# A context DeltaNet with its steps earlier and further apart in the call that retrieves experts, and its last scan step inside that call

## The chip, the cores and the metric

The kernel runs on one core of one Trainium2 chip. The metric is the device time of one execution, in microseconds (us). Engines are named as in the profile: PE is TensorE, DVE is VectorE, ACT is ScalarE, POOL is GpSimd, and SP is the queue that issues plain DMA.

## The reference

The model has two layers over 256 latent tokens (x) and 256 context tokens, of width 1024. Layer 0 mixes tokens by pooling, layer 1 by a bidirectional gated DeltaNet, and a PEER retrieval of experts follows in both. The context leaves after the DeltaNet of layer 1, where it only supplies the states from which the scans of x start.

```python
def delta_mixer(hx, hc, ...):            # layer 1
    qx, kx, vx, zx, gx, bx = dn_project(hx, ...)   # h @ w_in, conv of 5 taps, silu, l2norm
    qc, kc, vc, zc, gc, bc = dn_project(hc, ...)   # the context
    _, sc_f = gated_delta_chunk(qc, kc, vc, bc[0], gc[0], s0)           # context, forward
    ox_f, _ = gated_delta_chunk(qx, kx, vx, bx[0], gx[0], sc_f)         # x starts from it
    ...                                                                 # and both backward
def gated_delta_chunk(...):              # chunks of 64 tokens
    t_inv = inverse(eye + strict_lower(beta k k^T * decay))
    u, w, kg = t_inv @ (beta v), t_inv @ (beta k exp(g)), k exp(g_last - g)
    for each chunk i:                    # the scan
        v_new = u_i - w_i @ s
        s = s * exp(g_last_i) + kg_i^T @ v_new
def peer(h, ...):                        # per token: 8 heads x 16 experts
    y = sum over the 128 picks e of gate_e * gelu(u_tab[e] . h) * v_tab[e]
```

## The kernel before

Three calls of `sparse_peer` retrieve experts: g = 0 for the context in layer 0, g = 1 for x in layer 0, g = 2 for x in layer 1. A call has 256 picks. One pick serves 128 tokens (picks 0 to 127 the first half of the tokens, 128 to 255 the second): POOL gathers 128 rows of 8 KB, one for each token, into one of six slots (L2102). DVE makes the dot with the token (L1616), ACT the gelu (L828) and a diagonal matrix (L834), and PE adds the scaled row into PSUM with four matmuls (L2533): banks `pY[0]` and `pY[1]` in the first half, `pY[2]` and `pY[3]` in the second. A slot is free once PE has used it (`row_used`), and only then does POOL issue the gather six picks later.

Each engine runs its own program in order and meets the others at semaphores. Between the picks of x's call (g = 1), `context_step(i)` of each engine does a small piece of the context's DeltaNet: all engines have the same numbers for a step, the pick after which it comes. The order is:

- From pick 38, every `KV_STEP` = 5 picks, one of the 16 blocks of weights for k and v: ACT casts its high part, POOL subtracts for the low part (L2073), PE multiplies (24 matmuls), ACT and DVE do the five taps of the convolution.
- At picks 115 to 125, sums of the logs of decay and of the squares of k, and small tables of them on DVE.
- From `PREP` = 133, the preparation: PE transposes k and v in four banks (`c_banks`, that is `pY[0]`, `pY[1]`, `pG[0]`, `pG[1]`), ACT copies them out; the arguments of the decay and k k^T go into the same banks, and ACT takes exponentials at picks 133 and 149. These are picks at which ACT also loads the table of the exponential for the softmax of the next head (`gate_exp`, L807, at each pick that is 5 modulo 16).
- From `LEVELS`, twice (once for each pair of chunks, 157 and 212), five levels of the triangular inverse, `LEVEL_STEP` = 6 picks apart. A level is 64 small matmuls, products on DVE, 64 small matmuls, copies on ACT, transposes on DVE (L1506, L1511).
- From `UW` (187, 241) w and u, and from `SCAN` (196, 250) the scan steps: `context_ws` and `context_ds` on PE, `context_vn` and `context_update` on DVE (L1564). POOL makes `c_KG` for the scan (L2088) at picks 170, 173, 212 and 215.
- From pick 207 the first half of x's own norm (`X_HALF`).

After the call, the second half of x's norm follows, and then 24 + 4 blocks of x's own projection (`conv_blocks`), with taps on DVE (L1782), and 30 products on DVE for the conditioning of layer 1 (`late_mod`, L1746). The low parts of these blocks come from POOL (L2114 for the first two, then L2121). The context's last scan step stands here:

```python
            x_gain()
            context_update(1, 0, 1)          # DVE, after the call
            ...
            context_vn(1, 1)                 # DVE; PE: context_ws(1, 1) ahead of the blocks
            ...                              # PE: context_ds(1, 1, ..) behind blocks 0 and 2
            context_update(1, 1, 0); ...; context_update(1, 1, 1)   # among late_mod and taps
            ...
            pool.wait_ge(ws_mm, 8)           # POOL, ahead of the second low part (L2114)
            pool.wait_ge(normed, 6)
```

Behind the last matmul of the call, the work comes in this order: PE turns the second half of the tokens (L2283), DVE adds them to x (L1245), multiplies by the gain (L1268), scales by the inverse root (L1249, L1272), ACT takes the high part (L1008), DVE the low part (`x_rest`, L1278), and PE begins the blocks when all of it is there (L2265 to L2267).

Of the kernel before, what the change touches and what calls it, by code (L numbers as in the profile page):

```python
# [36 lines left out]
P = 128  # L37
# [58 lines left out]
X_HALF = {"turn": 207, "add": (210, 211), "square": 213, "mean": 216, "root": 217, "inverse": 221, "scale": 222, "shift": (233, 234), "high": 249, "low": 253}  # L96
# [10 lines left out]
def build(nc, a, out):  # L107
    ctx = ExitStack()
    with ctx:
# [243 lines left out]
        def scan_bank(q, d, last=False):  # L353
            return pG[d] if last else c_banks[2 * (1 - q) + d]

        def ws_bank(q, last=False):
            return pG[q] if last else c_banks[q]
# [104 lines left out]
        kk_mm = sem("kk_mm")  # L462
        tabs = sem("tabs")
# [186 lines left out]
        def _(act):  # L650
# [38 lines left out]
            def context_step(i):  # L689
# [25 lines left out]
                if i == 122:  # L715
# [4 lines left out]
                if i == PREP:  # L720
# [4 lines left out]
                for t in range(2):  # L725
                    if i == PREP + 2 + 3 * t:
                        act.wait_ge(trans_mm, 2 * t + 2)
                        for f in range(2):
                            s.copy(c_KT[:, t, 4 * f:4 * f + 4], c_banks[f].rearrange("p (h i) -> p h i", i=P)).then_inc(kt_sb, 1)
                        for f in range(2):  # L730
                            s.copy(c_VT[:, t, 4 * f:4 * f + 4], c_banks[2 + f].rearrange("p (h i) -> p h i", i=P)).then_inc(vt_sb, 1)
                if i == PREP + 16:
# [35 lines left out]
                for j in range(AHEAD):  # L768
                    if i == X_HALF["high"] + 2 + j:
# [381 lines left out]
        def _(ve):  # L1151
# [278 lines left out]
            def context_step(i):  # L1430
# [25 lines left out]
                if i == 124:  # L1456
                    key_tables(0)
                if i == 125:
# [13 lines left out]
                for b in range(2):  # L1472
                    if i == PREP + 8 + 4 * b:
                        ve.wait_ge(arg_mm, b + 1)
                        for d in range(2):
                            ins = v.tensor_tensor(direction(c_BE[b], d), by_head(c_banks[d]), c_bt[b][:, d].unsqueeze(2).to_broadcast([P, HEADS, CH]), ALU.subtract)
                        ins.then_inc(be1, 1)
                if i == PREP + 19:
                    ve.wait_ge(kk_mm, 2)
                    ve.wait_ge(be2, 4)  # L1480
                    for b in range(2):
                        for d in range(2):
                            ins = v.scalar_tensor_tensor(direction(c_BE[b], d), by_head(c_banks[2 * (1 - b) + d]), -1.0, direction(c_BE[b], d), ALU.mult, ALU.mult)
                    ch.mark(ins)
# [1443 lines left out]
```

## Time and profile before

| what | us |
|---|---|
| time, median of 3 runs (lowest to highest) | 2557.77 (2556.53 to 2559.01) |
| the profiled execution, its own time | 2572.24 |
| its span, first to last instruction | 2570.4 |
| x's call, from its first dot to its last matmul | 854.6 to 1564.4 |
| from there to the first matmul of x's blocks | 1564.4 to 1580.5 |
| x's blocks, until DVE goes on with the decay (L1406) | 1580.5 to 1663.8 |

Times of rows are counted from the start of the span. The profiled execution takes 14.5 us more than the median of the runs; all durations below are from it.

### The profile page before, as it was taken

The numbers are of one execution on the slowest core, as the hardware profiler recorded it, in microseconds if no ns is written. First come the engines' busy times: TensorE is split into PE (matmuls) and PEld (weight loads), VectorE is DVE, ScalarE is ACT, GpSimd is POOL, SyncE is SP. The second block draws the span as 40 slices with busy tenths as digits, with TensorE's granted clock in tenths as the row PEclk, the third lists the DMA queues.
The fourth block names the chain that finished last, engine by engine and source line by source line (L and its number), as shares of the span: only waits on it lengthen the run. The fifth ranks groups of instructions, "written<-read, shape, count | busy, mean of one in ns | idle before, by whom it ended". The sixth has DMA issues, their size and how long they took to land.

```text
span 2570.4 us, 33221 instructions
## 1 busy us (share of the span) xinstructions
PE 2167.2 (84%) x11048; PEld 1184.2 (46%) x11048; DVE 1903.3 (74%) x5186; ACT 1104.2 (43%) x3063; POOL 917.4 (36%) x860
## 2 busy tenths in 40 slices
PE   7789987787877789889889898998879977777777
PEld 4545542343433345445445456976755522232222
DVE  5667887877777686787888877956576767777674
ACT  5445544433434344554434443632344433343343
POOL 0033333333333434544443333721223333333332
PEclk8899999999999999999999999999989999999999
DMA  9499999999999999999999996810269999999997
GB/s 360 149 400 420 411 421 419 409 411 420 412 414 420 409 379 367 406 400 414 399 373 397 375 395 240 318 34 2 83 251 420 414 420 421 419 413 421 411 417 307
DMA packets 142534, 923.52 MB, mean 359 GB/s; under 512 B 16448, under 2 KB 16608, under 8 KB 43168
## 3 DMA queue, kind: packets, MB, share of 16 engines
q0 software_dynamic: 111696, 810.17, 77.2%
q1 hardware_dynamic: 30672, 111.31, 11.5%
q8 instruction: 84, 1.38, 0.2%
q14 instruction: 82, 0.67, 0.1%
HBM read 920.35 MB, written 1.06 MB: 358 GB/s over the span
## 4 chain that ended last, share of the span: by engine, by line
DMA 37%; PE 33%; DVE 16%; issue 7%; ACT 6%; POOL 2%; SPq 0%; POOLq 0%; DVEq 0%; ACTq 0%
DMA buf<-in_experts,buf 36%; PE pY L2533 18%; DVE buf L1616 7%; PE pY L2293 3%; POOL lo L2121 2%; PE pS L2293 1%; PE pG L2293 1%; ACT buf L834 1%; ACT buf L813 1%; PE pS L2265 1%; PE pS L2266 1%; PE pS L2267 1%; PE pY L2265 1%; PE pY L2266 1%; PE pY L2267 1%
## 5 line engine op out<-in xcount | busy, mean ns | idle before, releaser
L2533 PE MATMUL pY<-buf 128*128 128x512 f32 x3072 | 1478.4, 616 | 326.4 <-ACT buf L834 323.7
L2102 POOL DMA_INDIRECT buf<-in_experts,buf x768 | 756.7, 985 | 1303.9 <-PE pY L2533 1245.6
L2533 PEld LDWEIGHTS pY<-buf 128*128 128x128 f32 x3072 | 544.7, 191 | 1155.8 <-ACT buf L834 708.2
L1616 DVE SCALAR_TENSOR_TENSOR buf<-pS,buf 128x1024 f32<-128x1024 f32 x384 | 468.7, 1222 | 236.2 <-DMA buf<-in_experts,buf 233.3
L1616 DVE SCALAR_TENSOR_TENSOR buf<-pG,buf 128x1024 f32<-128x1024 f32 x384 | 468.6, 1223 | 220.9 <-DMA buf<-in_experts,buf 215.9
L828 ACT ACTIVATE buf<-buf 128x1 f32<-128x1 f32 x768 | 154.8, 202 | 1035.8 <-DVE buf L1616 1034.5
L834 ACT ACTIVATE buf<-buf 128x128 f32<-128x128 f32 x768 | 296.7, 386 | 0.1
L813 ACT ACTIVATE buf<-ident,buf 128x128 f32<-128x128 f32 x768 | 296.8, 386 | 0.0
L2265 PE MATMUL pY<-h_hi,hi 128*128 128x256 f32 x480 | 151.7, 316 | 8.8 <-DVE h_lo L1278 7.0
L2266 PE MATMUL pY<-h_lo,hi 128*128 128x256 f32 x480 | 136.8, 285 | 0.0
L2267 PE MATMUL pY<-h_hi,lo 128*128 128x256 f32 x480 | 136.7, 285 | 0.0
L2265 PE MATMUL pS<-h_hi,hi 128*128 128x256 f32 x352 | 112.8, 321 | 14.5 <-DVE lo L1339 6.3
L2121 POOL TENSOR_TENSOR lo<-raw,hi 128x1024 fp32r<-128x1024 f32 x32 | 76.2, 2396 | 109.5 <-ACT hi L684 109.5
L684 ACT CAST hi<-raw 128x1024 fp32r<-128x1024 f32 x104 | 107.2, 1035 | 5.5 <-DMA raw<-in_blocks 5.5
L2266 PE MATMUL pS<-h_lo,hi 128*128 128x256 f32 x352 | 102.1, 290 | 0.0
L2267 PE MATMUL pS<-h_hi,lo 128*128 128x256 f32 x352 | 102.1, 290 | 0.0
L2265 PEld LDWEIGHTS pY<-h_hi,hi 128*128 128x128 f32 x480 | 93.2, 194 | 18.7 <-issue 11.2
L2266 PEld LDWEIGHTS pY<-h_lo,hi 128*128 128x128 f32 x480 | 93.1, 194 | 8.2 <-issue 8.2
L2267 PEld LDWEIGHTS pY<-h_hi,lo 128*128 128x128 f32 x480 | 93.0, 194 | 0.0
L656 ACT ACT_TABLE_LOAD x64 | 82.1, 1283 | 1.1
L2265 PEld LDWEIGHTS pS<-h_hi,hi 128*128 128x128 f32 x352 | 70.4, 200 | 21.4 <-issue 15.0
L1339 DVE TENSOR_TENSOR lo<-raw,hi 128x1024 fp32r<-128x1024 f32 x56 | 68.0, 1221 | 7.5 <-ACT hi L684 7.4
(382 smaller groups left out, 2479.5 us busy)
## 6 DMA issues: line engine op xcount, KB each, us to landing
raw<-in_blocks SPq DMA_DIRECT2D x104, 512.0 KB, 7.3
buf<-in_mod_tiles SPq DMA_DIRECT2D x30, 512.0 KB, 5.3
g<-in_mod_tiles SPq DMA_DIRECT2D x26, 512.0 KB, 8.0
buf<-in_experts,buf POOLq DMA_INDIRECT x768, 10.5
raw<-in_mod_wT SPq DMA_DIRECT2D x20, 512.0 KB, 6.9
buf<-in_mod_wT SPq DMA_DIRECT2D x20, 512.0 KB, 8.1
buf<-in_window SPq DMA_DIRECT2D x2, 1024.0 KB, 11.9
buf<-in_keysT POOLq DMA_DIRECT2D x2, 1024.0 KB, 5.2
```

The costliest lines, as they stand in the source:

```text
L684: s.copy(hi[slot][:, :, :], raw[slot][:, :, :]).then_inc(hi_ready, 1)
L813: s.activation(gate_id[:, i % DIAG_RING], ident[:, :], ACT.Copy, scale=val[:, i:i + 1]).then_inc(gate_steps, 1)
L828: s.activation(acts[:, i:i + 1], dots[:, i:i + 1], ACT.Gelu).then_inc(gate_steps, 1)
L834: s.activation(diags[:, i % DIAG_RING], gate_id[:, i % DIAG_RING], ACT.Copy, scale=acts[:, i:i + 1]).then_inc(diag_ready, 1)
L1616: v.scalar_tensor_tensor(x, h_tok[NT * i // NPICK], 1.0, x, ALU.mult, ALU.mult, accum_out=dots[:, i:i + 1]).then_inc(dotted, 1)
L2102: g_.indirect_dma_start(rows_uv[n % ROW_RING].rearrange("p a d -> p (a d)"), None, table, bass.IndirectOffsetOnAxis(expert[:, i:i + 1].bit ...
L2121: g_.tensor_tensor(lo[slot][:, :, :], raw[slot][:, :, :], hi[slot][:, :, :].bitcast(F32), ALU.subtract).then_inc(lo_ready, 1)
L2265: t_.matmul(out, hi[slot][:, c, :], h_hi[:, c, :], start=(c == 0), stop=False)
L2266: t_.matmul(out, hi[slot][:, c, :], h_lo[:, c, :], start=False, stop=False)
L2267: mm = t_.matmul(out, lo[slot][:, c, :], h_hi[:, c, :], start=False, stop=(c == NC - 1))
L2293: return t_.matmul(o, l, x, start=start, stop=stop, skip_group_check=True)
L2533: mm = t_.matmul(pY[:, 2 * r + hf, :], diags[:, i % DIAG_RING], rows_uv[n % ROW_RING][:, 1, GRP * hf:GRP * hf + GRP], start=(k == 0), stop ...
```

## The change

The blocks of k and v come every 4 picks, not 5. The sums move from pick 115 to 99 (`SUMS`). The preparation moves from picks 133 to 155 to picks 108 to 128 (`TURN`, `ARG`, `KK`), and uses the two later banks, `pY[2]` and `pY[3]` (`prep_banks`), which the call's second half begins to fill at pick 128; k and v are therefore turned one after the other, with a copy between. ACT's exponentials of the preparation move to picks 108 and 121. PE's wait at pick 128 is for the last reading of the two banks (`kk_read`). The levels begin at picks 134 and 192, 7 picks apart. `c_KG` is made at picks 140, 143, 192 and 195. Of the scan, `context_update(1, 0, 1)` and all of the last step stand at picks 241 to 249 (`LAST`), in the same banks as the steps ahead of them. The wait of POOL for `normed` is gone. The cut diff:

```diff
-KV_STEP = 5
-PREP = 133
-LEVEL_STEP = 6
-LEVELS = (157, 212)
-UW = (187, 241)
-SCAN = (196, 250)
+KV_STEP = 4
+SUMS = 99
+TURN = 108
+ARG = (116, 118)
+KK = (120, 123)
+KG_PICK = (140, 192)
+LEVEL_STEP = 7
+LEVELS = (134, 192)
+UW = (167, 225)
+SCAN = (176, 234)
+LAST = 242
-X_HALF = {"turn": 207, "add": (210, 211), ..., "shift": (233, 234), "high": 249, "low": 253}
+X_HALF = {"turn": 187, "add": (190, 191), ..., "shift": (206, 207), "high": 240, "low": 243}
...
+        prep_banks = [pY[:, 2], pY[:, 3]]
# ACT
-                if i == 122:
+                if i == SUMS + 5:
                     act.wait_ge(l2_mm, 1)
...
-                if i == PREP:
+                if i == TURN:
                     act.wait_ge(tabs, 2)
                     for b in range(2):
                         s.activation(ex[:, b], tab[:, b], ACT.Exp).then_inc(ex_ready, 1)
...
-                    if i == PREP + 2 + 3 * t:
+                    if i == TURN + 4 * t + 1:
+                        act.wait_ge(trans_mm, 2 * t + 1)
+                        for f in range(2):
+                            s.copy(c_KT[:, t, 4 * f:4 * f + 4], prep_banks[f]...).then_inc(kt_sb, 1)
+                    if i == TURN + 4 * t + 3:
                         act.wait_ge(trans_mm, 2 * t + 2)
...
-                if i == PREP + 16:
+                if i == ARG[1] + 3:
                     act.wait_ge(be1, 2)
# DVE
+                if i == SCAN[1] + 7:
+                    context_update(1, 0, 1)
+                if i == LAST + 2:
+                    context_vn(1, 1)
+                for q in range(2):
+                    if i == LAST + 5 + 2 * q:
+                        context_update(1, 1, q)
...
             x_gain()
-            context_update(1, 0, 1)
             x_logs(0)
...
-            context_vn(1, 1)
             ve.wait_ge(h_split, 4 * NC)
...
-            context_update(1, 1, 0)
...
-                if p == 0:
-                    context_update(1, 1, 1)
# POOL
-                        if i == (PREP + 37, SCAN[0] + 16)[b] + 3 * d:
+                        if i == KG_PICK[b] + 3 * d:
...
                     pool.wait_ge(ws_mm, 8)
-                    pool.wait_ge(normed, 6)
# PE
+                if i == LAST:
+                    context_ws(1, 1)
+                if i == LAST + 3:
+                    context_ds(1, 1)
...
                     if g == 1 and i == NPICK // 2:
-                        pe.wait_ge(evacuated, E2 + 2 + NKV)
-                        pe.wait_ge(tabs, 2)
+                        pe.wait_ge(kk_read, 2)
...
-            context_ws(1, 1)
...
             for j in range(RING):
+                if j == 0:
+                    pe.wait_ge(s_upd, 9)
                 s_block(None, KD + NKV, E2 + NKV, j, pY[:, j, 0:T], RING)
-                if j in (0, 2):
-                    context_ds(1, 1, (j // 2,))
```

## Rows read from the trace of the kernel before

**Rows 1.** The page: the gathers' queue (packets, MB), and issues of blocks (KB each).

```profile
q0 software_dynamic: 111696, 810.17, 77.2%
...
raw<-in_blocks SPq DMA_DIRECT2D x104, 512.0 KB, 7.3
```

**Rows 2.** Windows: us; busy PE, PEld, DVE, ACT, POOL; clock, DMA share, GB/s.

```profile
957.50:1193.20 235.70, 209.36 (x761) 116.23 (x761) 180.00 (x512) 115.23 (x315) 111.59 (x95) 0.96 0.97 391
1193.20:1292.60 99.40, 87.28 (x345) 40.20 (x344) 78.85 (x228) 49.46 (x148) 42.57 (x43) 0.97 1.00 400
1292.60:1375.20 82.60, 75.15 (x761) 40.76 (x760) 72.28 (x212) 34.05 (x114) 32.14 (x31) 1.00 0.98 388
1375.20:1443.70 68.50, 63.15 (x336) 32.06 (x335) 53.54 (x175) 28.33 (x91) 28.84 (x28) 0.98 1.00 399
1443.70:1523.40 79.70, 74.91 (x774) 41.98 (x772) 66.87 (x181) 36.83 (x116) 28.10 (x30) 1.00 0.98 374
1523.40:1561.20 37.80, 36.01 (x247) 20.43 (x246) 21.09 (x35) 17.74 (x54) 12.38 (x12) 1.00 0.92 353
1561.20:1580.50 19.30, 9.89 (x80) 7.43 (x78) 16.42 (x39) 8.59 (x18) 4.68 (x2) 0.96 0.49 191
1580.50:1663.80 83.30, 81.43 (x667) 80.31 (x668) 78.37 (x176) 44.32 (x58) 55.09 (x23) 0.97 0.84 309
```

**Rows 3.** The same view: around the first block, and an undisturbed stretch.

```profile
960.00:980.00 20.00, 20.00 (x64) 12.03 (x63) 10.47 (x27) 5.59 (x20) 7.09 (x6) 0.72 0.63 222
...
1420.00:1440.00 20.00, 15.15 (x40) 6.34 (x39) 18.70 (x66) 5.50 (x21) 10.43 (x9) 0.97 1.01 421
```

**Rows 4.** Groups of instructions from 957.5 to 1193.2 (81 picks, 16 blocks).

```profile
L2533 PE MATMUL pY<-buf 128*128 128x512 f32 x327 | 159.2, 628 | 26.3 <-ACT buf L834 26.2
```

**Rows 5.** Groups of instructions from 1292.6 to 1375.2 (30 picks, five levels).

```profile
L2533 PE MATMUL pY<-buf 128*128 128x512 f32 x121 | 56.7, 608 | 8.7 <-ACT buf L834 8.7
...
L2293 PE MATMUL pY<-parts 64*64 64x64 f32 x320 | 11.5, 221 | 0.0
L2293 PE MATMUL pG<-parts 64*64 64x64 f32 x320 | 11.0, 218 | 0.0
...
L2088 POOL TENSOR_TENSOR buf<-parts,g 128x1024 f32<-128x1024 f32 x2 | 3.8, 1902 | 0.0
...
L1602 DVE TENSOR_TENSOR buf<-buf 128x16 f32<-128x16 f32 x2 | 2.6, 1277 | 0.1
```

**Rows 6.** Groups on ACT from 1193.2 to 1292.6 (picks 119 to 156).

```profile
L723 ACT ACT_TABLE_LOAD x1 | 1.3, 1283 | 0.0
...
L807 ACT ACTIVATE buf<-buf 128x16 f32<-128x16 f32 x2 | 0.4, 200 | 0.0
```

**Rows 7.** Timeline after the call: start us, us, instruction, idle before it.

```profile
1569.33 2.16 DVE L1564 SCALAR_TENSOR_TENSOR buf<-buf,g,pY 128x128 f32<-128x128 f32 x8
1569.94 0.37 ACT L1017 ACTIVATE buf<-pY,cols 128x128 f32<-128x128 f32 x1 [1.25 <-PE pY L2289]
...
1571.62 0.96 DVE L1249 RECIPROCAL buf<-buf 128x128 f32<-128x128 f32 x1
...
1573.34 2.45 ACT L1008 ACTIVATE h_hi<-buf,mods 128x128 fp32r<-128x128 f32 x8 [3.02 <-DVE buf L1272]
1574.08 2.34 POOL L2114 TENSOR_TENSOR lo<-raw,hi 128x1024 fp32r<-128x1024 f32 x1 [20.04 <-DVE buf L1272]
...
1577.75 2.34 POOL L2121 TENSOR_TENSOR lo<-raw,hi 128x1024 fp32r<-128x1024 f32 x1 [1.33 <-ACT hi L684]
...
1580.55 0.58 PE L2265 MATMUL pY<-h_hi,hi 128*128 128x256 f32 x1 [6.96 <-DVE h_lo L1278]
...
1585.90 1.16 PE L2293 MATMUL pG<-buf 64*128 64x128 f32 x16
```

**Rows 8.** All of L1278 (the low part of x): shortest, median and longest, ns.

```profile
L1278 DVE SCALAR_TENSOR_TENSOR h_lo<-buf,mods,h_hi x8: 337/338/2434, 1574.6 to 1580.2; 128x128 fp32r<-128x128 f32 x8
```

**Rows 9.** Timeline of DVE: the first taps of x's blocks.

```profile
1590.91 3.21 DVE L1782 SCALAR_TENSOR_TENSOR buf<-pY,g,buf 128x254 f32<-128x254 f32 x8
```

More of the change, by code:

```diff
@@ L87 @@
 FIN = {"turn": 134, "add": (137, 138), "square": 139, "gain": 140, "mean": 141, "root": 143, "inverse": 153, "scale": 154}
-KV_STEP = 5
-PREP = 133
-LEVEL_STEP = 6
-LEVELS = (157, 212)
-UW = (187, 241)
-SCAN = (196, 250)
+KV_STEP = 4
[9 more added lines that the diff above has]
+LAST = 242
 GAP_TILES = 4
 PAIR_TILES = (0, 3, 2, 2, 3, 2, 3, 2, 3, 2, 2, 2)
-X_HALF = {"turn": 207, "add": (210, 211), "square": 213, "mean": 216, "root": 217, "inverse": 221, "scale": 222, "shift": (233, 234), "high": 249, "low": 253}
+X_HALF = {"turn": 187, "add": (190, 191), "square": 193, "mean": 196, "root": 197, "inverse": 203, "scale": 204, "shift": (206, 207), "high": 240, "low": 243}
 def q_pick(j):
@@ L351, in level_out, with scan_bank @@
             return c_banks[gi][:, T:2 * T].rearrange("p (h i) -> p h i", h=4)
[L353 to L357, printed above, removed]
+        def scan_bank(q, d):
+            return c_banks[2 * (1 - q) + d]
+        prep_banks = [pY[:, 2], pY[:, 3]]
         def context_conv(j):
@@ L462, in build @@
         kk_mm = sem("kk_mm")
+        kk_read = sem("kk_read")
         tabs = sem("tabs")
@@ L768, in context_step @@
                 for j in range(AHEAD):
-                    if i == X_HALF["high"] + 2 + j:
+                    if i == X_HALF["high"] + 4 + j:
                         act.wait_ge(u_mm, 4)
@@ L1564, in context_update @@
                         ins = v.scalar_tensor_tensor(state[d][:, h, :], state[d][:, h, :], ex[:, b, d, 2 + cc, h:h + 1],
-                                                     scan_bank(q, d, b + st == 2)[:, P * hh:P * hh + P], ALU.mult, ALU.add)
+                                                     scan_bank(q, d)[:, P * hh:P * hh + P], ALU.mult, ALU.add)
                 ins.then_inc(s_upd, 1)
@@ L1764, in _ @@
             ve.wait_ge(c_late_in, 16)
-            for k in range(GAP_TILES - 1):
+            for k in range(GAP_TILES):
                 late_mod(k, c_late)
-            context_update(1, 1, 0)
-            late_mod(GAP_TILES - 1, c_late)
             def taps(p):
@@ L2448, in context_ds @@
                     pe.wait_ge(vn, 4 * b + 2 * st + 2)
-                for q in qs:
-                    if b + st == 2 and q:
-                        pe.wait_ge(s_upd, 8)
+                for q in range(2):
                     for hh in range(4):
@@ L2455, in context_ds @@
                             h = 4 * q + hh
-                            mm = mm1(scan_bank(q, d, b + st == 2)[:, P * hh:P * hh + P], c_KG[r, d, h, :], c_UM[r, st, h, :])
+                            mm = mm1(scan_bank(q, d)[:, P * hh:P * hh + P], c_KG[r, d, h, :], c_UM[r, st, h, :])
                     mm.then_inc(ds_mm, 1)
```

85 lines of the change are left out of this document (44 added, 41 removed).

## The prediction

> **What bounds the kernel now.** I read the windows first, because the change touches two stages with different limits. In x's call the DMA share is 0.92 to 1.00 and the rate 353 to 400 GB/s [rows 2], so the gathers set the pace. A pick moves 810.17 MB / 768 = 1.055 MB [rows 1]; in an undisturbed stretch the rate is 421 GB/s [rows 3], which makes 2.50 us a pick, and a block of 512 KB costs 1.25 us of the same DMA. What the call takes beyond that is loss, and each window shows it as its length x (1 - rate / 421). From 957.5 on that is 16.8, 5.0, 6.5, 3.6, 8.9 and 6.1 us, together 47 us. Of the 16.8 us, 9.4 lie in the 20 us around the first block, at 222 GB/s [rows 3], which the change leaves where it is. In the two windows that hold the levels (59 picks) 15.4 us are lost, 0.26 us a pick.
>
> Behind the call nothing is gathered. Up to 1580.5 the path goes through DVE and ACT [rows 7], and PE stands idle until the low part of x is there. From 1580.5 to 1663.8 DVE is busy 78.4 of 83.3 us and the DMA 0.84 [rows 2]: that stage is DVE's, and it starts late because its first taps wait for PE's first two blocks [rows 9].
>
> **The change, part by part.**
>
> *After the call.* (a) `context_update(1, 0, 1)` takes 2.16 us at 1569.33 [rows 7]. Without it the inverse root, at 1571.62, could start at 1569.5, but the root that it needs ends at 1569.94 + 0.37 = 1570.31. So about 1.25 us are gained, not 2.16, and the high part begins at 1572.1.
>
> (b) The low part is eight instructions of 0.34 us by the median, but two of them took up to 2.43 us [rows 8], and together they last from 1574.65 to 1580.5. The two long ones lie under the two subtractions of POOL at 1574.08 and 1577.75, each 2.34 us [rows 7]. After the change the first of these needs `ws_mm`, not `normed`; `context_ws(1, 1)` comes at pick 242, so this subtraction runs during the call. The other waits for ACT's cast behind the high part, which moves 1.25 us earlier with it and so begins near 1576.5. By then the low part, paced by the high part (2.45 us for eight pieces, from 1572.1) plus a last half of four pieces, about 1.1 us, is over at 1575.7. PE starts its blocks there and not at 1580.55: 4.8 us, of which (a) is 1.25. If POOL's second subtraction fell on the low part again, 2.43 - 0.34 = 2.1 us of the 4.8 would be lost. SBUF — State Buffer in the Trainium skill (Who interferes with whom) has a rule for this: a DVE instruction with two SBUF inputs and a GpSimd one that reads SBUF lock each other out for a whole instruction. The two long instructions agree with it, 1.9 to 2.4 us beside POOL's 2.34; by the rule all eight run at their median length with POOL silent, and the sum stays as it is.
>
> (c) `context_ds(1, 1)` stood between PE's blocks, 1.16 us behind block 0 [rows 7] and about as much behind block 2, both ahead of the fourth block, which the second pair of taps waits for. That is 2.3 us more. Block 0 took 5.35 us, from 1580.55 to 1585.90 [rows 7], after 7.0 us without work; a block elsewhere takes 3.1 (below). I expect it at PE's lower clock again, since 5.8 us without work are left ahead of it.
>
> (d) DVE is relieved of `context_vn` and two more updates of 2.16 us. This is no further gain: the taps wait for PE's blocks, and begin 4.8 to 6 us earlier than 1590.91 [rows 9] by (b) and (c). From then on DVE is full and has no gap to give, so the whole stage moves with them. Sum after the call: 4.8 + 2.3 = 7.1 us; bounds 5 (POOL meets the low part again) and 9 (block 0 at the higher clock, 2.2 us shorter).
>
> *In the call: the levels.* A level costs PE (11.5 + 11.0) / 5 = 4.5 us and a pick 56.7 / 30 = 1.89 us [rows 5]. With 6 picks PE needs 15.8 us for 15.0 us of DMA, and the window measures 82.6 / 5 = 16.5. With 7 picks it needs 17.7 for 17.5; with the same 0.7 us of gaps 18.4, so a level loses 0.9 us instead of 1.5. Ten levels: 6 us gained. Bounds: nothing, if the waits between engines and not PE's load set the loss; 15 us, if the whole loss goes.
>
> *The blocks every 4 picks.* The bytes are the same, so nothing is won in DMA time. PE's load rises: a pick is 159.2 / 81 = 1.97 us [rows 4], and a block (209.4 - 159.2) / 16 = 3.1 us at most. For 5 picks that is 12.9 us in 13.75 of DMA, for 4 picks 11.0 in 11.25. I take 3 us lost; bounds 0 and 8 (0.5 us a block).
>
> *The preparation at 108 to 128.* The same PE work, transposes, arguments and products, in 20 picks that also lie close behind the sums, with twice as many turns between PE and ACT. Each of these waits is of one pick's distance, but PE always has the next diagonal matrix in hand, so a wait of ACT for PE costs little. What is added is on ACT. The exponentials stood at picks 133 and 149, whose number is 5 modulo 16, and shared the softmax's table: L807 runs twice here, and L723 has a load of 1.28 us [rows 6] which then serves L807 too. At picks 108 and 121 they need a load of their own and another back to gelu: four loads, 5.1 us of ACT. The logarithm and a silu now both come at pick 104, four loads in one place. So ACT holds the picks up by 5.1 us of loads at 104, 2.6 at 108 and 2.6 at 121, plus the operations themselves; the six slots hide several us of a hold, as the old window shows, which had two such holds and lost 5.0 us over 38 picks [rows 2]. I take 2 us lost; bounds 0 (all hidden) and 7 (the four added loads and as much again of waits as they hide now). ScalarE: Activation LUTs in the Trainium skill (What ACT_TABLE_LOAD costs) speaks against the change more strongly: about 2.66 us for every switch with its drain. By that page the four would be 10.6 us, of which in the same proportion 4 us would show, and the sum would be 2550; the row has 1.28 us with no idle time ahead of it. PE's wait at pick 128 costs nothing: the dot of pick 128 comes behind DVE's last reading in DVE's own order.
>
> *`c_KG` on POOL.* It takes 1.9 us, and L1602, a product of only 16 columns, has a mean of 1.28 us in that window [rows 5]: POOL's picks 170 and 173 fall into DVE's routing (picks 0 to 7 modulo 16). At 140 and 143 POOL, up to six picks ahead, meets DVE behind its routing. 1 us gained; bounds 0 and 4.
>
> *The last scan step at 241 to 249.* PE takes on about 4.6 us (`context_ds` is two pieces of 1.16 us [rows 7], `context_ws` has as many matmuls) and DVE three updates and `context_vn`, 7.8 us, where the last picks held PE at 36.0 of 37.8 us and DVE at 21.1 [rows 2]. The levels and w, u now end at pick 230, so this load takes the place of theirs, and picks 250 to 255 carry no step. Cover: 15 picks are 37 us of DMA, for which PE needs 15 x 1.89 + 4.6 = 33; without it the 4.6 us of PE would show. I take a gain of 1 us; bounds 4 lost, 4 gained.
>
> Sum in the call: 6 - 3 - 2 + 1 + 1 = 3 us gained. With 7.1 us behind the call: 10 us. The profiled execution of 2572.2 us would become 2562; it lies 14.5 us above the median of the runs, so I take the same 10 us off that: 2548.
>
> **Rivals.** (1) *The call pays what the gap saves.* Place: ACT and PE at picks 96 to 128. If the holds at 104, 108 and 121 add up, because PE's 11.0 us in 11.25 leaves no time to catch up, more than the slots hide is lost each time. Then 7 us in the preparation and 8 with the blocks against 6 from the levels and 7 behind the call leave the time as it was, -1 to +3 us: 2557 to 2561. For it: PE's load in [rows 4]; against it: in the old window of the preparation, with holds of 3 to 5 us, only 5.0 us were lost in 99.4 [rows 2].
> (2) *Slower: PE's clock falls under the blocks.* Ahead of the first block PE's granted clock is 0.72 over 20 us, and 9.4 us are lost there [rows 3]; a block at the lower level, 1.2 GHz, takes the 5.35 us of [rows 7]. If the longer holds of ACT leave PE idle often enough for this to come back, picks 38 to 128 become PE's: 90 x 1.97 us, 16 blocks of c us, some 24 us of sums, preparation and waits against 90 x 2.50 + 16 x 1.25 = 245 us of DMA, where 12.4 us are lost now. With c = 3.1 that is 6 us over; the time is 5 us slower from 30 us over, that is c = 4.6; at c = 5.0 it is 11 us slower, 2569; 2563 to 2572. Against it: the clock in the two old windows is 0.96 and 0.97, the first block included [rows 2].
> (3) *The levels give back all.* If seven picks make PE faster than the DMA, 12 to 15 us come from them: 2538 to 2542. For it: in the window from 1193.2, with PE at 0.88, only 0.13 us a pick are lost [rows 2]; against it: in the levels PE's waits are on DVE's products, which stay.
>
> **Chances.** My forecast with its own range, 2543 to 2552: 0.5. Rival 3: 0.13. Within 5 us either way, rival 1: 0.20. Slower by over 5 us, rival 2: 0.17. About 0.2%, 5 us, is what a measurement of this kernel can tell from no change. So faster 0.63, same 0.20, slower 0.17. The range reaches from 2537 (9 us behind the call, 12 in it) to 2561 (5 us behind it, 8 lost in it).
>
> **What would show it.** PE's first block of x comes about 11 us behind the last matmul of the call, not 16, and L1278 is 0.34 us throughout. From the last matmul of the call to the end of the taps is 7 us shorter. In the levels the rate is above 400 GB/s, against 388 and 374. Around picks 100 to 128 it falls below 400. The prediction is wrong if the call as a whole gets longer by more than 5 us, which the window from its first dot to its last matmul (709.8 us now) shows at once.

## The result: 15 us slower, and the profile after

| kernel | median us (lowest to highest) | runs | ratio to before, 95% interval |
|---|---|---|---|
| before | 2557.77 (2555.51 to 2560.86) | 5 | |
| changed | 2572.81 (2568.84 to 2576.36) | 5 | 1.0053 [1.0033, 1.0074] |

The forecast was 2548, 2537 to 2561; the result lies outside the range, on the side that had a chance of 0.17. The profiled execution took 2576.3 us. The sign that the prediction named for its being wrong is there: from its first dot to its last matmul the call lasts 716.2 us, against 709.8 (713.3 against 704.0 in a second profile of each kernel). All kernels are told in the same windows from here on: x's call by the dots of its picks 34, 48, 104, 128 and 255. Of the changed kernel (columns as in [rows 2]):

```profile
946.62:987.07 40.45, 36.89 (x152) 22.26 (x151) 30.36 (x84) 17.45 (x51) 18.78 (x18) 0.96 0.98 381
987.07:1163.95 176.88, 149.01 (x576) 84.33 (x575) 141.62 (x391) 87.03 (x228) 83.32 (x67) 0.96 0.94 374
1163.95:1232.41 68.46, 60.09 (x283) 29.18 (x284) 49.69 (x140) 39.68 (x103) 28.59 (x29) 0.95 0.95 368
1232.41:1568.18 335.77, 309.81 (x2293) 160.67 (x2293) 271.75 (x801) 146.23 (x470) 131.18 (x131) 0.98 0.98 394
```

The same stretches of the kernel before, from a second profile of it (2568.46 us; the first lay at 2572.24):

```profile
945.62:992.41 46.79, 42.89 (x139) 24.86 (x138) 30.33 (x83) 16.41 (x50) 18.32 (x17) 0.82 0.84 326
992.41:1155.14 162.73, 137.94 (x489) 73.74 (x488) 132.62 (x379) 86.74 (x226) 80.55 (x67) 0.98 1.01 410
1155.14:1214.13 58.99, 55.87 (x210) 30.67 (x209) 44.74 (x139) 29.39 (x87) 24.39 (x25) 1.00 1.00 403
1214.13:1553.76 339.63, 316.43 (x2370) 165.97 (x2368) 276.27 (x777) 152.30 (x485) 134.07 (x134) 0.97 0.98 393
```

Loss is counted as in the prediction, length x (1 - rate / 421). With the second row: 176.88 x (1 - 374 / 421) = 19.7 us against 162.73 x (1 - 410 / 421) = 4.3. So the picks with the blocks lose 15 us more, at 374 GB/s where 421 can be had, and PE's granted clock is 0.96 there. The picks of the preparation lose 8.6 against 2.5, at a clock of 0.95. The levels and the scan (last rows) lose 21.5 against 22.6, though a level now has 7 picks. The last column below is the time from the last dot of this call to the first dot of the next.

The kernels in the lower rows are told in the next section, each under the name that it has here.

| loss in us, by one profile each | 34 to 48 | 48 to 104 | 104 to 128 | 128 to 255 | to the next call |
|---|---|---|---|---|---|
| before, first profile | 11.0 | 5.4 | 1.1 | 27.9 | 340.5 |
| before, second | 10.6 | 4.3 | 2.5 | 22.6 | 342.2 |
| changed, first | 3.8 | 19.7 | 8.6 | 21.5 | 335.6 |
| changed, second | 1.9 | 17.3 | 7.3 | 23.3 | 332.7 |
| `k4_alone` | 2.9 | 16.0 | 0.4 | 21.7 | 340.5 |
| `k4_silu` | 1.2 | 7.8 | 1.3 | 26.0 | 339.7 |
| `silu_early` | 10.8 | 6.2 | 4.5 | 22.3 | 335.3 |
| `phase` | 2.4 | 8.2 | 8.6 | 19.8 | 330.0 |
| `silu_phase` | 4.8 | 3.8 | 4.6 | 19.9 | 330.7 |
| `silu_phase_split` | 1.6 | 2.7 | 3.7 | 23.2 | 330.0 |

Where the loss of the blocks comes from is seen in the timeline of the changed kernel around pick 72 (start us, us, instruction, idle before it and who ended it). Its line numbers are 5 to 14 above those of the kernel before: the dot is L1630, POOL's subtraction for the low part L2081, the four matmuls of a pick L2546. DVE's routing is its choosing of the experts for the next head, in the first 8 of every 16 picks (L1611 here).

```profile
1063.36 2.88 DVE L1611 CAST buf<-buf 128x16 int32<-128x16 f32 x1
1063.80 2.39 POOL L2081 TENSOR_TENSOR lo<-raw,hi 128x1024 fp32r<-128x1024 f32 x1
...
1067.89 0.20 ACT L835 ACTIVATE buf<-buf 128x1 f32<-128x1 f32 x1 [4.71 <-DVE buf L1630]
...
1068.70 1.28 ACT L707 ACT_TABLE_LOAD   x1
1070.00 1.06 ACT L707 ACTIVATE buf<-buf 128x1024 f32<-128x1024 f32 x1
1071.07 1.28 ACT L661 ACT_TABLE_LOAD   x1
...
1072.47 0.46 ACT L703 ACTIVATE buf<-pY,g 128x256 f32<-128x256 f32 x1
...
1072.96 1.00 DVE L1450 SCALAR_TENSOR_TENSOR buf<-pY,g,buf 128x254 f32<-128x254 f32 x2 [3.96 <-ACT buf L703]
...
1073.65 5.40 PE L2546 MATMUL pY<-buf 128*128 128x512 f32 x8 [2.93 <-ACT buf L841]
```

Three things follow one another. At pick 71 POOL's subtraction for a block (2.39 us) lies on a cast of DVE's routing, which takes 2.88 us and not 0.18; ACT waits 4.71 us for the next dot and has nothing in hand. At pick 72 ACT then takes the silu of four blocks with its two table loads, 3.8 us, *ahead* of the next block's centre tap (L703), because both now stand at the same pick: silu at 6 picks behind its block, the tap at 2 behind the next block, which comes 4 later. DVE waits 3.96 us for this tap, no dot is made meanwhile, and PE stands idle for 2.93 us. Then PE's eight matmuls take 5.40 us, where in the second profile eight took 3.68 at a granted clock of 1.00. The windows of these stretches show the clock:

```profile
1060.60:1068.70 8.10, 6.56 (x32) 4.29 (x32) 7.96 (x12) 2.45 (x7) 4.59 (x4) 1.00 1.01 422
1068.70:1073.60 4.90, 1.98 (x4) 0.68 (x4) 0.91 (x4) 4.86 (x8) 0.94 (x1) 1.00 1.04 416
1073.60:1078.20 4.60, 4.54 (x7) 2.02 (x8) 4.57 (x8) 3.06 (x6) 0.59 (x1) 0.63 0.66 274
```

Behind the idle stretch the granted clock is 0.63, a mixture of 2.4 and 1.2 GHz, and the rate falls to 274 GB/s. Which part of that is the clock's and which the idle time's is taken up below. The pair meets at picks 55 and 56, 71 and 72, 87 and 88, since 4 picks divide the 16 of the routing: with 5 picks a block, POOL's subtraction wandered through the routing, now it stands at the same four places of it each time. In the old profile it stretched five instructions of DVE by 7.4 us in sum, in the new one seven by 14.5; in the second profiles it is five by 9.5 and six by 14.7.

### The profile page after: what moved, and what is told of

It is laid out like the page before. It is cut to its first block, busy times and chain, and to the rows that moved or that the text cites. A ratio compares the mean times of both kernels' runs of the same rounds, so it can differ in the third digit from the quotient of the medians.

```text
span 2574.5 us, 33227 instructions
## 1 busy us (share of the span) xinstructions
PE 2170.1 (84%) x11048; PEld 1185.2 (46%) x11048; DVE 1906.1 (74%) x5186; ACT 1109.9 (43%) x3067; POOL 917.9 (36%) x860
## 3 DMA queue, kind: packets, MB, share of 16 engines
q1 hardware_dynamic: 30672, 111.31, 11.4%
## 4 chain that ended last, share of the span: by engine, by line
DMA 37%; PE 32%; DVE 15%; issue 7%; ACT 7%; POOL 2%; SPq 0%; POOLq 0%; DVEq 0%; ACTq 0%
DMA buf<-in_experts,buf 36%; PE pY L2546 17%; DVE buf L1630 7%; PE pY L2300 3%; POOL lo L2128 2%; PE pS L2300 2%; PE pG L2300 1%; ACT buf L841 1%; ACT buf L820 1%; PE pS L2272 1%; PE pS L2273 1%; PE pS L2274 1%; ACT L661 1%; ACT L814 1%; PE pY L2272 1%
## 5 line engine op out<-in xcount | busy, mean ns | idle before, releaser
L2546 PE MATMUL pY<-buf 128*128 128x512 f32 x3072 | 1480.6, 616 | 331.9 <-ACT buf L841 328.4
L2546 PEld LDWEIGHTS pY<-buf 128*128 128x128 f32 x3072 | 544.6, 192 | 1161.7 <-ACT buf L841 713.8
L1630 DVE SCALAR_TENSOR_TENSOR buf<-pS,buf 128x1024 f32<-128x1024 f32 x384 | 469.0, 1223 | 231.2 <-DMA buf<-in_experts,buf 228.0
L1630 DVE SCALAR_TENSOR_TENSOR buf<-pG,buf 128x1024 f32<-128x1024 f32 x384 | 467.9, 1223 | 203.1 <-DMA buf<-in_experts,buf 198.4
L2272 PE MATMUL pS<-h_hi,hi 128*128 128x256 f32 x352 | 114.2, 324 | 14.5 <-DVE lo L1346 6.3
L2273 PEld LDWEIGHTS pS<-h_lo,hi 128*128 128x128 f32 x352 | 71.7, 204 | 5.8 <-issue 5.7
## 6 DMA issues: line engine op xcount, KB each, us to landing
buf<-in_window SPq DMA_DIRECT2D x2, 1024.0 KB, 11.4
```

Of the source, the lines that this page charges most:

```text
L1630: v.scalar_tensor_tensor(x, h_tok[NT * i // NPICK], 1.0, x, ALU.mult, ALU.mult, accum_out=dots[:, i:i + 1]).then_inc(dotted, 1)
L2272: t_.matmul(out, hi[slot][:, c, :], h_hi[:, c, :], start=(c == 0), stop=False)
L2273: t_.matmul(out, hi[slot][:, c, :], h_lo[:, c, :], start=False, stop=False)
L2546: mm = t_.matmul(pY[:, 2 * r + hf, :], diags[:, i % DIAG_RING], rows_uv[n % ROW_RING][:, 1, GRP * hf:GRP * hf + GRP], start=(k == 0), stop ...
```

## The experiments

All ratios are to runs of the kernel before on the same chip. The first question was which part holds the loss.

**Only the blocks every 4 picks**, `k4_alone` (`-KV_STEP = 5`, `+KV_STEP = 4` in the kernel before).

> The kernel before with one edit: the 16 context blocks come every 4 picks (38 to 98) and not every 5 (38 to 113). Preparation, levels, scan and the work behind the call stay. Theory A (the blocks every 4 picks are the term that was mis-sized: my sum had 3 us lost, bounds 0 to 8; the trace of the changed kernel shows 19.9 us lost over these picks against 7.4): 8 to 13 us slower than before, 2566 to 2571, with the loss between the first taps and the last block near 20 us. Rival B (the preparation in the later banks and its table loads hold the call up): 1 to 4 us slower, 2559 to 2562.

2571.06 us, 1.0051 [1.0037, 1.0065]. This one number of the diff costs as much as the whole change; the preparation alone (rival B) is out as the main cause.

**Silu one pick earlier**, `silu_early` (`kv_pick(j) + 6` becomes `kv_pick(j) + 5`), in the changed kernel.

> The changed kernel with one edit: the silu behind every fourth block is issued one pick earlier, so that it and its table loads no longer stand at the same pick as the next block's centre tap. Theory A1 (the collision of silu and centre tap, 3 to 4 us of waiting of DVE and PE at picks 56, 72, 88 and 104, is most of what the blocks lose): 5 to 8 us faster than the changed kernel, 2565 to 2568, and DVE's waits for ACT's centre tap fall from 23 us to under 8. Rival A2 (PE's load of 11.0 us in 11.25 is the cause and any stall only shows it): 0 to 2 us faster, 2571 to 2573.

2557.66, 0.9992 [0.9976, 1.0009]: 15 us back, more than either side had expected. DVE's waits for the tap between picks 48 and 104 (engine, whom it waited for: us, times, longest), first in the changed kernel and then here:

```profile
DVE buf L1450 <- ACT buf L703: 23.1, 6, 5.3
```

```profile
DVE buf L1450 <- ACT buf L703: 4.8, 3, 2.0
```

No idle stretch of PE over 2.1 us is left in these picks, and the clock is 1.00:

```profile
991.76:1155.27 163.51, 142.47 (x578) 82.67 (x576) 145.02 (x392) 88.14 (x229) 83.50 (x67) 1.00 1.00 405
```

**POOL's subtraction shortened**, `no_lo`: to one of eight column groups (14 of the 16 blocks, those of which POOL makes the low part, then lack most of it; the expectation says 13): `lo[slot][:, 0:1, :]`.

> The changed kernel, in which POOL's subtraction for 13 of the context blocks is made on 1 of 8 column groups, so that POOL holds DVE for about 0.3 us and not 2.4; this leaves out most of the low part of these blocks. Theory A3 (POOL's subtraction, which with 4 picks a block always meets the same instructions of DVE's routing, costs the picks 2 us in two of four blocks): 4 to 8 us faster than the changed kernel, 2565 to 2569. Rival A2 (PE's load): 0 to 2 us faster. If silu and POOL only cost what their waits show, this gains less than silu_early.

2556.63, 0.9991 [0.9977, 1.0004]: it gains as much as moving silu, though DVE's waits for the tap stay at 15.7 us. Picks 48 to 104 lose 5.0 us in its profile.

**Blocks of two products**, `two_products`: high x low left out.

> The changed kernel, in which the 16 context blocks are made of two products per column group and not three (high times high and low times high; high times low is left out), about 1 us of PE less for each block. Theory A2 (PE's 11.0 us in 11.25 of DMA leaves no time to catch up, so each stall stays): 8 to 13 us faster than the changed kernel, 2560 to 2565, though silu and POOL stand where they stood. Rivals A1 and A3 (stalls longer than the ring of rows hides, whatever PE's load): 0 to 4 us faster, 2569 to 2573.

2564.54, 1.0015 [1.0001, 1.0030]: 8 us, at the lower end of what A2 gave. So PE's load has a part in it: with less of it, and silu and POOL where they stood, about half of the loss is gone. That the load alone keeps each stall (A2) does not stand beside the two kernels above, which got all of it back with the load as it was. The one profile can't explain the 8 us: it is of the slowest of the twelve runs (2576.07), with a clock of 0.92 and 16.1 us lost in picks 48 to 104.

**POOL's subtraction moved** behind the routing, `phase`, nothing left out:

```diff
-                    if i == kv_pick(j - AHEAD) + 7:
+                    if i == kv_pick(j - AHEAD) + (7, 12, 10, 7)[j % RING]:
```

> The changed kernel with one edit: POOL's subtraction for blocks 1 and 2 of every four is issued 5 and 3 picks later, behind DVE's routing and not in it; nothing is left out. Theory A (POOL's subtraction stretches a copy or cast of DVE's routing from 0.18 to 2.2 or 2.9 us, six times in these picks, and together with silu ahead of the centre tap that is more than the ring of rows hides): as the kernel with the small subtraction, 2555 to 2561. Rival (that kernel was faster because POOL's work as such was gone, wherever it stands): 2568 to 2573.

2557.78, 0.9999 [0.9987, 1.0012]. So it is the place of POOL's work and not its amount. DVE still waits 20.3 us for the taps here, as in `k4_alone`, but PE's idle stretches behind them are 2.27 us and not 2.93, and the rows of 0.99 and 400 GB/s are back:

```profile
988.34:1152.06 163.72, 141.91 (x565) 81.82 (x563) 129.33 (x392) 87.07 (x228) 82.39 (x67) 0.99 1.00 400
```

**Preparation in another order**, `prep_first`, with the early silu: `TURN = 113`, `ARG = (110, 112)`, `KK = (121, 123)`, exponentials at 117 and 133 beside softmax. And **all three edits together**, `best1`.

> The changed kernel with the early silu, and the preparation in another order: arguments first (picks 110 and 112), so that their four exponentials come at pick 117 beside softmax, then the transposes (113 to 119) and the products (121 and 123); the exponentials for ex and beta at pick 133 beside softmax; two pairs of table loads less. Theory C (in all traces the preparation loses 8 to 10 us over picks 104 to 128, most of it through the holds of ACT at 108 and 121): 4 to 7 us faster than the early silu alone, 2551 to 2554. Rival (its loss is PE's work in a place where PE has no room): 0 to 2 us faster, 2556 to 2558.

> All three: early silu, POOL's subtractions behind the routing, preparation in the other order. If each hides a stall of its own: 2545 to 2551, faster than before by 9 to 14 us. If the ring of rows already hides what is left once silu is moved: as the best of the three alone, 2552 to 2556.

2558.33, 0.9997 [0.9981, 1.0013], and 2559.87, 0.9998 [0.9985, 1.0010]. Two pairs of table loads less gain nothing: picks 104 to 128 lose 8.3 and 8.0 us in this order, against 4.5 with the early silu alone. In the trace DVE now waits up to 6.7 us for PE's products and ACT up to 3.9 for PE's transposes.

**The kernel before once more**, `before_again`, one profile.

> The kernel before, unchanged, for a second profile of it: the one that the prediction was worked out from lies 14.5 us above the median. If the surplus is in x's call, as the traces of five other kernels suggest (all else agrees within 3 us from trace to trace), the call from its first dot to its last is 690 to 700 us here and not 705, with the first block's 20 us losing 3 to 4 us and not 9.

2568.46; the call lasts 698.4 us, but the first block again lies in a slow stretch (10.6 us), so the second half of what was expected failed. This is taken up below.

**The changed kernel once more**, `after_again`, and **levels every 6 picks**, `silu_level6` (with the early silu).

> The changed kernel, unchanged, beside the next three on one chip. If its 15 us over the kernel before are its own and not those of one chip: 2568 to 2576, ratio 1.003 to 1.007. If it comes to 2555 to 2562, the two single edits that seemed to give 15 us back gave nothing.

> The changed kernel with the early silu, and the levels every 6 picks instead of every 7 from the same first pick; all else stands. By the prediction (PE needs 15.8 us for 15.0 of DMA with 6 picks, so 7 picks save 0.6 us a level): 4 to 8 us slower than the early silu alone, 2562 to 2566. Rival (picks 160 to 248 lose 16 to 19 us in every trace, with 6 picks a level as with 7, so the levels do not set that loss): 0 to 2 us either way, 2556 to 2560.

2572.16, 1.0056 [1.0034, 1.0077]: the result stands. 2560.08, 0.9987 [0.9971, 1.0004]: the median is 2.4 us above the early silu alone, the ratio 0.0005 below it, so no difference is seen. Its one profile loses 27.6 us from pick 128 on, against 22.3.

**Blocks every 4 picks and early silu in the kernel before**, `k4_silu`.

> The kernel before with the blocks every 4 picks and silu one pick earlier; preparation, levels, scan and the work behind the call stay. If the collision is the whole of what the blocks every 4 picks cost: as the kernel before, 2556 to 2562. If PE's load costs by itself: 2563 to 2568. The early silu of the changed kernel stands at 2557.7; what lies between is the preparation's loss (6 to 8 us by the traces) against the gain behind the call (8 us by the traces).

2564.13, 1.0019 [1.0005, 1.0034]: of the 13 us of `k4_alone` the early silu gives 8 back; about 5 stay with the blocks.

**Only the transposes ahead of pick 128**, `v1`: 3 picks apart, arguments at (128, 130), products at (133, 136), levels every 6 picks from 143 and 198, last step at 245.

> The changed kernel with the early silu and POOL's subtractions behind the routing, in which only the transposes stay ahead of pick 128, 3 picks apart and read 2 picks later; the arguments (128, 130), the exponentials beside softmax (117, 133) and the products (133, 136) go to banks that are free by then, the levels come every 6 picks from 143 and 198, and the last scan step at 245. Theory C2 (the preparation loses because each of eight turns between PE, ACT and DVE is read one pick later while PE lags by 2 to 4 picks): 4 to 7 us faster than the early silu alone, 2551 to 2554. Rival (its loss is PE's work itself, wherever it stands, or the levels with 6 picks take it back): 2557 to 2562.

2562.66, 1.0010 [0.9993, 1.0027]: no gain. Its profile shows both halves of the trade: picks 104 to 128 lose 3.1 us only, picks 128 to 255 lose 31.3.

**Early silu and POOL's move**, `silu_phase`, the preparation as in the changed kernel; then the same **with the exponentials of `ex` and `beta` at pick 133**, `silu_phase_ex`.

> The changed kernel with the early silu and with POOL's subtractions behind the routing; the preparation stays in the changed kernel's own order. By the DMA's idle time in the traces, the two together bring picks 48 to 104 from 17 to 20 us of loss to about 3 (the kernel with all three edits lost 2.7 there), and the preparation in this order lost 4 to 4.5 us with the early silu, where the other order lost 8: 2550 to 2555, faster than the kernel before. Rival (the ring of rows hides POOL's part once silu is moved): 2556 to 2560.

> The same with the exponentials for ex and beta at pick 133, where softmax's table is loaded anyway, and not at 108; one pair of table loads less (2.6 us of ACT) and three operations less of ACT in the preparation. Theory C (ACT's holds cost the preparation its 4 to 8 us): 2 to 3 us faster than the kernel without this edit. Rival C2 (the turns between PE, ACT and DVE, each read one pick later while PE lags): within 1 us of it.

2552.82, 0.9976 [0.9956, 0.9996], faster than both kernels. With the other place for the exponentials 2559.13, 0.9983 [0.9964, 1.0001]: not faster, so theory C did not show here either; four of its twelve runs lie at 2547 to 2550, the other eight at 2557 to 2564.

**One more pair of table loads at picks 108 and 121**, `loads_twice`, and **the products of picks 120 and 123 made twice**, `kk_twice`, each with the early silu.

> The changed kernel with the early silu, in which the two holds of ACT in the preparation (picks 108 and 121) get one more pair of table loads each, 5.1 us of ACT added in all. Theory C (the holds add up because the ring of rows has no slack left there): 3 to 6 us slower than the early silu alone, 2561 to 2564. Rival C2 (what is lost is lost in turns): 0 to 2 us slower, 2557 to 2560.

> The changed kernel with the early silu, in which PE makes each of the 128 products of the preparation (picks 120 and 123) twice, about 4 us of PE added; the result is the same. Rival C3 (picks 104 to 128 have become PE's: 20 picks, transposes, arguments and products need about what the DMA gives): 3 to 5 us slower than the early silu alone, 2561 to 2563. Theory C: 0 to 1 us slower. C2 (the product's reader on DVE waits for PE, 3.6 us in the trace, and now longer): 2 to 4 us slower.

2561.68, 1.0004 [0.9988, 1.0020], and 2556.29, 0.9981 [0.9965, 0.9997]. By the ratios, 5.1 us of added loads cost 3 us beside the early silu alone, which is not clear of the noise of the two, and 4 us of added PE work cost nothing. In the profile of the first, one of its slowest runs (2569.91), an idle stretch of PE of 4.67 us appears behind pick 121, and picks 104 to 128 run at 0.93 and lose 12.3 us; in the second they run at 1.00 and lose 5.6. C3 (PE's load) is out.

**DVE's low part of the tokens in two places**, picks 34 and 36, on the best kernel so far (`silu_phase`, so `silu_phase_split`) and on the kernel before (`before_split`).

```diff
-                    if after and i == (120, 34)[g]:
-                        h_low(g + 1, after)
+                    if g == 0 and i == 120:
+                        h_low(1, after)
+                    if g == 1 and i in (34, 36):
+                        h_low(2, after, ((i - 34) // 2,))
```

> The changed kernel with the early silu and POOL's subtractions behind the routing, and one more edit: DVE's two halves of the low part of the tokens (1.22 us each) stand at picks 34 and 36 and no longer both at 34, where PE waits 2.8 us in every trace. Theory D (behind this wait PE's granted clock falls in some executions, 0.63 to 0.65 over picks 34 to 38 in 8 of 18 traces, 20.8 to 21.4 us against 13.6 at 1.00; without the long wait it does not fall): all runs lie where the faster nine of the kernel without this edit lay, 2547 to 2554, median 2548 to 2551. Rival (the clock falls for another reason): as without it, median 2551 to 2555 with a quarter to a half of the runs at 2558 to 2567.

> The kernel before with that one edit. Theory D: 3 to 6 us faster than the kernel before, 2553 to 2557, its slowest runs below 2562, and no wait of PE over 2 us ahead of pick 35. Then part of what the prediction read as loss (9.4 us in the 20 us around the first block) belongs to an execution and not to the kernel. Rival: 2557 to 2562, as the kernel before.

2550.74, 0.9963 [0.9949, 0.9977], and 2556.63, 0.9982 [0.9970, 0.9995]. Both are faster than the kernel before, and the slowest runs are 2558.3 and 2562.0. The expectation's "8 of 18" is a miscount: seven traces have the clock at 0.63 to 0.65, an eighth has 0.80.

## Why the prediction was wrong

**The step that failed: the blocks every 4 picks.** The term was "3 us lost; bounds 0 and 8", worked out from PE's load, 11.0 us in 11.25. The load was not too small (PE is busy 142.5 us of 163.5 over picks 48 to 104 of `silu_early`, where the sum gives 56 x 1.97 + 13 x 3.1 = 151), and it was not what decided: the sum had no term for waits. Measured alone the step costs 13 us (1.0051); by the profiles it is 11 alone (16.0 against 4.3 and 5.4) and 14 in the changed kernel (17.3 and 19.7). About 8 of the 13 are silu ahead of the centre tap; the other 5 are shown as a difference only, and that POOL's places are their cause is likely, since `silu_phase` loses 3.8 us there, but it was not run alone in the kernel before. The sum of work per pick could not show it. What had to be asked of the new spacing is which steps now have the same pick number (6 = 2 + 4) and which periods now divide each other (4 and 16). Both are in the code; the prediction names silu at pick 104 and not at 56, 72 and 88.

**Neither rival had the whole of it.** The time is that of rival 2 or just above (2563 to 2572, chance 0.17), and what it says is seen: longer holds of ACT leave PE idle, and in the first profile the clock falls behind each of the three holds. But the picks did not become PE's, as that rival has it: PE is busy 149.0 of their 176.9 us. And the clock is the smaller part of the price. In `k4_alone` the third hold is like the others, and the clock behind it stays at 1.00:

```profile
1117.72 1.98 PE L2533 MATMUL pY<-buf 128*128 128x512 f32 x4 [1.57 <-ACT buf L834]
1122.63 1.99 PE L2533 MATMUL pY<-buf 128*128 128x512 f32 x4 [2.94 <-ACT buf L834]
```

The 30 us around each of the three holds, in `k4_alone`:

```profile
1014.10:1044.10 30.00, 25.55 (x91) 13.57 (x90) 20.78 (x56) 17.45 (x43) 14.18 (x12) 0.94 0.89 332
1064.30:1094.30 30.00, 25.49 (x90) 13.76 (x89) 19.50 (x52) 16.24 (x40) 13.97 (x13) 0.94 0.92 358
1114.70:1144.70 30.00, 25.15 (x92) 13.46 (x90) 21.16 (x60) 14.34 (x41) 12.26 (x12) 1.00 0.92 350
```

And in `no_lo`, where silu still stands ahead of the tap but POOL does not hold DVE, and PE is idle for 2.4 us each time:

```profile
1008.80:1038.80 30.00, 27.18 (x104) 15.28 (x104) 20.49 (x57) 17.45 (x43) 10.27 (x13) 0.94 0.98 383
1055.90:1085.90 30.00, 27.63 (x106) 15.77 (x104) 20.08 (x50) 16.24 (x40) 10.80 (x13) 0.94 1.00 400
1101.80:1131.80 30.00, 26.73 (x106) 15.14 (x104) 20.60 (x55) 13.95 (x40) 10.55 (x13) 1.00 1.01 420
```

Both stalls with a lower clock behind them lose 6.3 and 4.5 us, both with the clock at 1.00 lose 5.1; one stall loses 2.7 and 1.5 with the lower clock and 0.1 without it. So what a hold costs is mostly PE's idle time beyond what the six slots hide, and the clock adds some 2 us where it falls behind the shorter one. The three holds are the whole loss of these picks: 15.9 of 16.0 us here, 19.3 of 19.7 in the first profile of the changed kernel. That more is lost each time than the slots hide is the mechanism of rival 1 (chance 0.20), which put it at picks 104 to 121, with 7 us lost there and 8 with the blocks. That either of two edits gives all of it back shows that no stall alone is the cause: the slots hide one of them, and POOL's hold of DVE at pick 71 spends just what silu at 72 would need. SBUF — State Buffer in the Trainium skill (Who interferes with whom) names copies and casts, beside instructions with two SBUF inputs, among those that GpSimd can block for a whole instruction. The trace agrees: a copy of 0.18 us took 2.17, a cast 2.88, and in other cycles of 16 picks the product of two inputs in SBUF (L1616 of the changed kernel) took 2.67 and not 0.18.

**The preparation**, "2 us lost, bounds 0 and 7", cost 6.2 by the profiles (8.6 and 7.3 against 1.1 and 2.5), near its upper bound. The named place was right, the price was not:

```profile
1169.04:1173.70 4.66, 0.00 (x1) 0.00 (x1) 2.14 (x13) 4.60 (x11) 0.94 (x1) 0.89 1.00 383
1173.70:1180.50 6.80, 6.80 (x9) 2.90 (x10) 4.59 (x21) 5.80 (x17) 0.94 (x1) 0.57 0.57 199
```

At pick 104 silu and the logarithm, with four loads between 1166.02 and 1172.77, leave PE without any work for 4.66 us. Meanwhile the gathers run on at 383 GB/s; behind it they fall to 199, with PE at 0.57 of its clock. How much of this the clock adds is not shown: in all five traces with this hold it fell. With silu one pick earlier the stretch does not occur, and 4.5 us are lost, so some 3.5 of the 6.2 are this place; the rest is near the 2 us foretold. The rule of ScalarE: Activation LUTs in the Trainium skill (What ACT_TABLE_LOAD costs) for a switch with its drain, about 2.66 us, is not what the rows show: the load takes 1.28 us and the next instruction begins 0.01 to 0.02 us later.

**The levels**, "6 us gained", with 1 us each for `c_KG` and the last scan step. Picks 128 to 255 lose 21.5 and 23.3 us where the two profiles before lost 27.9 and 22.6, a mean of 2.9 gained in place of 8, with the old preparation's own loss in it; preparation and levels together lost 3.3 us where 6 gained were forecast. `c_KG` did what was foretold: in the kernel before it stretched two instructions of DVE by 1.6 and 2.2 us, in the changed one by 0.4 and, in the second profile, 0.7 us in all. PE's level cost as expected (in the first level stretch 9.2 + 8.8 us for four levels, as [rows 5] per level), but 7 picks instead of 6 in the same place gave no difference in time. So what these picks lose is in the main not PE's surplus of work over the DMA; what it is was not settled.

**Behind the call**, "7.1 us, bounds 5 to 9", was right in sum: from last dot to next first dot 335.6 and 332.7 us against 340.5 and 342.2, a mean of 7.2. Its steps, in the timeline of the changed kernel, first profile:

```profile
1575.60 3.60 PE L2296 MATMUL pY<-buf,cols 128*128 128x128 f32 x16
...
1579.70 0.95 DVE L1256 RECIPROCAL buf<-buf 128x128 f32<-128x128 f32 x1 [2.46 <-ACT buf L1024]
...
1582.73 2.31 DVE L1285 SCALAR_TENSOR_TENSOR h_lo<-buf,mods,h_hi 128x128 fp32r<-128x128 f32 x8 [0.74 <-ACT h_hi L1015]
...
1585.09 0.58 PE L2272 MATMUL pY<-h_hi,hi 128*128 128x256 f32 x1 [5.90 <-DVE h_lo L1285]
...
1585.83 2.70 POOL L2128 TENSOR_TENSOR lo<-raw,hi 128x1024 fp32r<-128x1024 f32 x1 [22.65 <-ACT hi L689]
1586.22 3.40 DVE L1760 SCALAR_TENSOR_TENSOR buf<-buf 128x1024 f32<-128x1024 f32 x1
...
1595.18 3.59 DVE L1792 SCALAR_TENSOR_TENSOR buf<-pY,g,buf 128x254 f32<-128x254 f32 x9
```

And in its second profile:

```profile
1570.45 2.09 PE L2296 MATMUL pY<-buf,cols 128*128 128x128 f32 x16
...
1573.04 0.95 DVE L1256 RECIPROCAL buf<-buf 128x128 f32<-128x128 f32 x1 [0.90 <-ACT buf L1024]
...
1578.43 0.58 PE L2272 MATMUL pY<-h_hi,hi 128*128 128x256 f32 x1 [5.89 <-DVE h_lo L1285]
```

Step (b) is seen as worked out: the low part is eight instructions in 2.31 us, and L1285 lies between 344 and 352 ns, where [rows 8] had up to 2434. Step (a) is seen in the second profile: the inverse root waits 0.90 us for ACT's root, and PE begins 11.4 us behind the last matmul of the call (at 1567.0), where 11 were foretold. In the first the granted clock is 0.54 over the 16 matmuls of the mean, which take 3.60 us and not 2.09, and PE begins 13.0 us behind (1572.1). Step (c) holds: the first block has no `context_ds` behind it.

**The profile that the sum started from.** In both profiles of the kernel before the 20 us around the first block were slow, and the forecast took them for the kernel's own. It left them out of the change, so the sum is not wrong by them. PE's groups behind pick 34 in the kernel before, first profile:

```profile
953.15 2.70 PE L2533 MATMUL pY<-buf 128*128 128x512 f32 x4 [2.81 <-ACT buf L834]
955.64 3.46 PE L2299 MATMUL pY<-g,buf 128*128 128x32 f32 x16
958.91 3.76 PE L2533 MATMUL pY<-buf 128*128 128x512 f32 x4
```

In the second profile of the changed kernel:

```profile
951.20 1.98 PE L2546 MATMUL pY<-buf 128*128 128x512 f32 x4 [2.81 <-ACT buf L841]
953.02 1.87 PE L2306 MATMUL pY<-g,buf 128*128 128x32 f32 x16
954.72 1.96 PE L2546 MATMUL pY<-buf 128*128 128x512 f32 x4
```

With the low part split, on the best kernel:

```profile
952.82 1.98 PE L2548 MATMUL pY<-buf 128*128 128x512 f32 x4 [1.68 <-ACT buf L841]
954.64 1.87 PE L2308 MATMUL pY<-g,buf 128*128 128x32 f32 x16
956.34 1.96 PE L2548 MATMUL pY<-buf 128*128 128x512 f32 x4
```

The same wait of 2.81 us ahead of the first group is followed by the full clock in one execution and by half of it in the other, 21 us for picks 34 to 38 against 13.6. With the shorter wait neither of the two profiles has the slow stretch, and the runs have no second, slower group. That the length of the wait is the reason is likely by this and not shown: 6 of the 18 traces with the long wait kept the full clock too.

**The account.** By the profiles, changed against before, picks 34 to 48 left out: blocks +13.7, preparation +6.2, levels and scan -2.9, behind the call -7.2, together +9.8 us. The times differ by 15.0 us in the first measurement and by 0.0056 x 2560 = 14.3 in the second. The 4 to 5 us between are within what single profiles scatter (from pick 128 on, 27.9 and 22.6 for one kernel), and stay open. The best version keeps the gain behind the call and drops the collisions: 0.9963, some 9 us faster than before; the split on the kernel before is worth 5 (0.9982).

## What to carry to other kernels

When a periodic step is respaced, write down the picks of every step of every engine modulo the old and new period: steps that never met will meet each time, and a period that divides another turns an average loss into a fixed one. Cost a hold by what the engine behind it has in hand at that moment; two holds that the slots each hide don't hide together when one follows the other. And look at the granted clock of what comes behind a long idle stretch of PE, but price the stretch itself first: here the idle time beyond what the slots hid was the larger part.

## What was not expected of the hardware

Kernels that are alike up to this point, with the same wait of 2.81 to 2.85 us of PE behind pick 34, keep the full clock in some executions and fall to half in others: in 18 traces with this wait the granted clock over picks 34 to 38 was 0.63 to 0.65 seven times, 0.80 once, 0.89 four times and 1.00 six times (0.89 and 1.00 in the two traces of the changed kernel itself). With a wait of 1.68 and 1.70 us it stayed at 1.00 in both traces. That is no rule for all waits of that length: in the second profile of the kernel before, the clock stands at 0.55 for 3.8 us behind a wait of 1.87 us (at 1025.2), and the gathers run at 427 GB/s meanwhile. The two groups of runs of `silu_phase_ex`, 7 us apart at their edges, may be the two outcomes behind pick 34: its one profile, of a run in the slower group, has 0.63 there, and the faster group has no profile.
